# Recurrence woven into the projections, finer address ranges and 256-column slabs in a hybrid layer on eight cores

**Trace summary.** The page is one execution under the profiler, slowest core; times in us unless marked ns, Lnnn a source line. Parts: engine busy times, 40 slices in busy tenths (PEclk is TensorE's granted clock), DMA queues, the critical chain, the costliest instruction groups (busy, mean ns, idle before and its releaser), DMA issues.

```text
span 1946.4 us, 32221 instructions; the slowest of 8 cores (1931.5 to 1946.4 us)
## 1 busy us (share of the span) xinstructions
PE 1780.6 (91%) x13582; PEld 1211.8 (62%) x13582; DVE 512.1 (26%) x893; ACT 492.4 (25%) x907; POOL 150.3 (8%) x108
## 2 busy tenths in 40 slices
PE   0799898999739999899999999999999997999997
PEld 0346576766425545444566666666666676999996
DVE  1307626365563232134311111111111110000004
ACT  2535537375532233331201001001001000110111
POOL 0000110111220200000000000000000000000000
PEclk9899899999859999999899999999999998999998
DMA  9567554766632991053496546645664539454454
GB/s 226 135 128 128 83 72 55 116 102 112 120 86 39 161 129 43 5 130 130 95 139 87 71 61 86 87 62 69 87 82 58 79 71 208 62 74 61 61 82 176
DMA packets 253467, 187.89 MB, mean 97 GB/s; under 512 B 3067, under 2 KB 246139, under 8 KB 249007
## 3 DMA queue, kind: packets, MB, share of 16 engines
q0 software_dynamic: 202048, 111.15, 44.4%
q1 hardware_dynamic: 51277, 74.68, 12.7%
HBM read 270.96 MB, written 27.91 MB: 154 GB/s over the span
## 4 chain that ended last, share of the span: by engine, by line
PE 87%; ACT 4%; DMA 3%; DVE 3%; issue 2%; another core or an unknown queue 1%; DVEq 0%; ACTq 0%; SPq 0%; POOLq 0%
PE PS L603 46%; PE PS L1200 16%; PE PS L1076 6%; PE PS L928 6%; PE PS L487 3%; PE PS L515 3%; PE PS L685 3%; DMA arena<-w_in 2%; PE PS L1220 1%; PE PS L446 1%; DVE arena L851 1%; PE PS L842 1%; ACT arena L772 1%; DMA arena<-xall 0%
## 5 line engine op out<-in xcount | busy, mean ns | idle before, releaser
L603 PE MATMUL PS<-arena 128*128 128x344 bf16 (+4 forms) x6144 | 926.0, 312 | 9.4 <-DVE arena L907 4.5
L603 PEld LDWEIGHTS PS<-arena 128*128 128x128 bf16 x6144 | 598.6, 98 | 318.7 <-issue 11.6
L1200 PE MATMUL PS<-arena 128*128 128x256 bf16 x2816 | 314.4, 275 | 12.8 <-DMA arena<-w_down 12.8
L1200 PEld LDWEIGHTS PS<-arena 128*128 128x128 bf16 x2816 | 277.8, 99 | 47.3 <-issue 12.9
L1159 DVE TENSOR_TENSOR arena<-PS,arena 128x352 bf16<-128x352 f32 (+1 forms) x132 | 68.3, 519 | 543.7 <-PE PS L603 538.1
L1157 ACT ACTIVATE arena<-PS 128x352 f32<-128x352 f32 (+1 forms) x132 | 60.7, 460 | 554.4 <-PE PS L603 554.3
L1076 PE MATMUL PS<-arena 128*128 128x512 bf16 x512 | 114.6, 385 | 0.0
L928 PE MATMUL PS<-arena 128*128 128x512 bf16 x496 | 111.6, 385 | 2.1 <-DVE arena L938 2.1
L1208 ACT ACTIVATE arena<-arena 128x256 bf16<-128x256 f32 x64 | 26.7, 418 | 307.4 <-DVE arena L1206 307.4
L1206 DVE TENSOR_TENSOR arena<-PS,arena 128x256 f32<-128x256 f32 x64 | 27.1, 424 | 276.4 <-PE PS L1200 268.6
L487 PE MATMUL PS<-arena 128*128 128x512 bf16 (+1 forms) x288 | 68.4, 399 | 32.9 <-DMA arena<-w_in 28.4
(11 more groups left out here) (146 smaller groups left out, 1115.9 us busy)
## 6 DMA issues: line engine op xcount, KB each, us to landing
arena<-xall SPq DMA_DIRECT2D x24, 1024.0 KB, 7.0
arena<-w_in POOLq DMA_DIRECT2D x24, 1024.0 KB, 11.4
arena<-w_gate POOLq DMA_DIRECT2D x22, 1024.0 KB, 10.7
arena<-w_up POOLq DMA_DIRECT2D x22, 1024.0 KB, 13.9
arena<-w_down POOLq DMA_DIRECT2D x8, 2816.0 KB, 21.9
arena<-w_in POOLq DMA_DIRECT2D x4, 2048.0 KB, 33.2
arena<-sh SPq DMA_DIRECT2D x16, 512.0 KB, 4.3
shn<-arena SPq DMA_DIRECT2D x16, 512.0 KB, 3.8
```

What stands on the lines that cost most here:

```text
L603: ins = e.matmul(ps(b)[:, 0:n], wv[:, k, m * 128:(m + 1) * 128], src3[:, k, c0:c0 + n], start=(k == 0), stop=(k == 15))
L1200: ins = e.matmul(ps(b)[:, 0:256], hm3[:, k, ti * 128:ti * 128 + 128], wv[:, k, :], start=(k == 0), stop=(k == NFF - 1))
```

**Timings so far.**

- time, median of 3: 1950.16 us (lowest 1949.16)
- profiled execution: 1948.21 us, span of its slowest core 1946.4 us
- spans of the eight cores: 1931.5 to 1946.4 us
- TensorE busy: 1780.6 us, 91% of the span
- VectorE / ScalarE / GpSimd busy: 512.1 / 492.4 / 150.3 us
- TensorE on the chain that ended last: 87%
- TensorE idle, ended by ScalarE at line 327 in three groups: 2.7 + 1.8 + 0.8 us

**Reference program.**

```python
z = _rmsnorm(h, g_mix) @ w_in                  # 2048 -> 6 * 1024 columns
q, f, i, og, ga, gb = split(z)
fgate = lb + (1 - lb) * sigmoid(f)
# group A, per head: S_t = diag(fgate_t) S_{t-1} + (1 - fgate_t) v_t^T,  o_t = S_t^T silu(q_t)
o_a = o * rsqrt(mean(o * o) + EPS) * hgrn_g * silu(og)
# group B: depthwise convolution of width 31 over u, a norm over 8 channel groups
u = ga * sigmoid(gb)
o_b = silu(groupnorm(conv(u, conv_w) + conv_b))
h = h + concat(o_a, o_b) @ w_out
hf = _rmsnorm(h, g_ffn)
h = h + (silu(hf @ w_gate) * (hf @ w_up)) @ w_down      # 5632 inner columns
```

**Patch.**

- Prefix: v and f come in four slabs of 256 columns from the ring of four, instead of two of 512. The 16 samples are put beside the last 16 prefix tokens, so that their v comes from the same matmuls (VS), and the ninth v tile of every head pair is left out. The loads of the core's own tokens are spread over the f slabs.
- `hgrn_bulk`, `recurrence`, `samples` and `conv_front` become generators; `weave` emits the recurrence and the samples of a pair between the projections of the next pair, and those of the last pair between the first three `conv_front`.
- Small buffers of the recurrence and the samples move to other addresses (in the mixed output among others, whose ranges are now tracked per chunk of 520 words), and the hidden activations are tracked per chunk as well.
- The convolution uses two bank pairs (3, 4 and 5, 6) in turn; its diagonals are built two groups ahead and its projections three.
- The copy of the old convolution states starts in the convolution. The output projection opens five banks at first instead of four. Each Y slab of the down product is loaded in the middle of the slab before it; before, all eight at once.

```diff
+            if self.step is not None:
+                c = tag[0] if isinstance(tag, tuple) else tag
+                self.subs[tag] = self.P.reg(self.lo + c * self.step, self.lo + (c + 1) * self.step, self, tag)
+                return self.subs[tag]
...
-        wP = [T(10520 + i * 4096, 4096) for i in range(2)]
         wb = [T(10520 + i * 2048, 2048) for i in range(4)]
...
+        xT8 = T(25080, 256)
+        xT83 = xT8.b.rearrange("p (k t) -> p k t", t=32)
+        VS = T(23536, 512)
...
-        wt0, wv0 = stream_wP(0, 2048)
+        wbi = [0]
+
+        def stream_wb(c0):
+            i = wbi[0] % 4
+            wbi[0] += 1
+            dma("pool", w3(wb[i], 256), w_in_v[:, :, c0:c0 + 256], wr=[wb[i].r], key="wb%d" % i, nb=2.1e6)
+            return wb[i], w3(wb[i], 256)
+
+
+        vslab = [stream_wb(2048)]
         for ti, (t0, n) in enumerate(ptiles):
-            prep(ti, t0, n, xTp3, xTp.s(ti), t0, ti % 2 == 1)
-        op("dve", lambda e: e.tensor_copy(out=indb.b, in_=cst.f[:, C_IND:C_IND + 64]), [cst.r], [indb.r], cost=.2)
-        op("dve", lambda e: e.tensor_copy(out=idcb.b, in_=idc_f), [cst.r], [idcb.r], cost=.2)
+            prep(ti, t0, n, xTp3, xTp.s(ti), t0, False, 2094 if ti == 8 else None)
+            if ti in (0, 2, 4):
+                vslab.append(stream_wb(2048 + len(vslab) * 256))
...
-        for si in range(2):
-            wt, wv = (wt0, wv0) if si == 0 else stream_wP(1, 2560)
+        for si in range(4):
+            wt, wv = vslab[si]
             for ti, (t0, n) in enumerate(ptiles):
                 b = nxt("bulk", BULK)
-
-                def vm(e, b=b, t0=t0, n=n, wv=wv):
+                src, st0, sn, sreg = (xTp3, t0, n, xTp.s(ti)) if ti < 8 else (xT83, 0, 32, xT8.r)
+
+                def vm(e, b=b, st0=st0, sn=sn, wv=wv, src=src):
                     ins = None
                     for k in range(16):
-                        ins = e.matmul(ps(b)[0:n, :], xTp3[:, k, t0:t0 + n], wv[:, k, :], start=(k == 0),
+                        ins = e.matmul(ps(b)[0:sn, 0:256], src[:, k, st0:st0 + sn], wv[:, k, :], start=(k == 0),
                                        stop=(k == 15))
                     return ins
-                op("pe", vm, [wt.r, xTp.s(ti)], px=[b], cost=cpe(512, 16))
+                op("pe", vm, [wt.r, sreg], px=[b], cost=cpe(256, 16))
                 op("act", lambda e, b=b, ti=ti, n=n, si=si: e.activation(
-                    out=Vp3[0:n, ti, si * 512:(si + 1) * 512], in_=ps(b)[0:n, :], func=AF.Copy),
-                   [], [Vp.s((ti, si))], px=[b], cost=cact(512))
+                    out=Vp3[0:n, ti, si * 256:(si + 1) * 256], in_=ps(b)[0:n, 0:256], func=AF.Copy),
+                   [], [Vp.s((ti, si))], px=[b], cost=cact(256))
+                if ti == 8:
+                    op("act", lambda e, b=b, si=si: e.activation(
+                        out=VS.b[0:32, si * 256:(si + 1) * 256], in_=ps(b)[0:32, 0:256], func=AF.Copy),
+                       [], [VS.s(si)], px=[b], cost=cact(256))
...
-        for sf in range(2):
-            wt, wv = stream_wP(sf, 1024 + sf * 512)
-            for m in range(4):
-                h = sf * 4 + m
+        for sf in range(4):
+            wt, wv = stream_wb(1024 + sf * 256)
+            for m in range(2):
+                h = sf * 2 + m
...
-            if sf == 0:
-                for ti, (t0, n) in enumerate(mtiles):
-                    prep(9 + ti, 1040 + t0, n, xT3, xT.s(ti), t0, True)
+            for ti in range(sf * 3, min(sf * 3 + 3, 9)):
+                t0, n = mtiles[ti]
+                prep(9 + ti, 1040 + t0, n, xT3, xT.s(ti), t0, True)
...
-        scm_ = [T(51576, 256), T(51832, 256)]
-        osq_ = [T(52088, 256), T(52344, 256)]
-        orr_ = [T(42312, 512), T(52600, 512)]
-        Snb_ = [T(24065, 512), T(43016, 512)]
+        scm_ = [T(7920, 256), T(8176, 256)]
+        osq_ = [T(7400, 256), T(7656, 256)]
+        orr_ = [T(40968, 512), T(41480, 512)]
+        Snb_ = [T(23024, 512), T(41992, 512)]
...
-            for ti in range(9):
-                c0, n = 30 + ti * 128, 128 if ti < 8 else 16
+                    if bi == 2:
+                        later.append(decay_chain(gp, m))
+                    yield
+            for ti in range(8):
+                c0, n = 30 + ti * 128, 128
...
+        def weave(front, backs):
+            marks = []
+            for (g, at) in backs:
+                marks.append((g, set(at)))
+            i = 0
+            for _ in front:
+                i += 1
+                for (g, at) in marks:
+                    if i in at:
+                        next(g, None)
+            for (g, at) in marks:
+                for _ in g:
+                    pass
+
+        R_AT = [1, 3, 4, 6, 7, 9, 10, 12, 13, 15, 16, 18, 19, 20]
+        S_AT = [5, 11, 17, 22]
         for gp in range(4):
-            hgrn_bulk(gp)
-            if gp:
-                samples(gp - 1)
-            recurrence(gp)
+            weave(hgrn_bulk(gp), [(recurrence(gp - 1), R_AT), (samples(gp - 1), S_AT)] if gp else [])
...
+        def build_diag(g):
             Dg = Dg_[g % 2]
-            op("dve", lambda e: e.tensor_tensor(
-                out=Dg.b.rearrange("p (j c) -> p j c", c=128),
-                in0=idcb.b.unsqueeze(1).to_broadcast([128, 31, 128]),
-                in1=cwh.f[:, g * 31:g * 31 + 31].unsqueeze(2).to_broadcast([128, 31, 128]), op=ALU.mult),
-                [idcb.r, cwh.r], [Dg.r], cost=4.3)
+            for (ja, jb) in ((0, 16), (16, 31)):
+                op("dve", lambda e, ja=ja, jb=jb: e.tensor_tensor(
+                    out=Dg.b.rearrange("p (j c) -> p j c", c=128)[:, ja:jb, :],
+                    in0=idcb.b.unsqueeze(1).to_broadcast([128, jb - ja, 128]),
+                    in1=cwh.f[:, g * 31 + ja:g * 31 + jb].unsqueeze(2).to_broadcast([128, jb - ja, 128]),
+                    op=ALU.mult), [idcb.r, cwh.r], [Dg.s(ja)], cost=2.2)
...
         def conv_back(g):
             u, Dg = ub_[g % 3], Dg_[g % 2]
             D3 = Dg.b.rearrange("p (j c) -> p j c", c=128)
+            b0 = CPAIR[g % 2]
             for hf in range(2):
                 def cv(e, hf=hf):
                     ins = None
                     for j in range(31):
-                        ins = e.matmul(ps(4 + hf), D3[:, j, :], u.b[:, hf * 512 + j:hf * 512 + j + 512],
+                        ins = e.matmul(ps(b0 + hf), D3[:, j, :], u.b[:, hf * 512 + j:hf * 512 + j + 512],
                                        start=(j == 0), stop=(j == 30))
                     return ins
-                op("pe", cv, [Dg.r, u.r], px=[4 + hf], cost=cpe(512, 31))
+                op("pe", cv, [Dg.r, u.r], px=[b0 + hf], cost=cpe(512, 31))
...
+        def fronts(gs, banks_):
+            for g in gs:
+                if g // 2 not in slabs:
+                    a = stream_wb(5120 + (g // 2) * 256)
+                    slabs[g // 2] = a + stream_wb(4096 + (g // 2) * 256)
+                wg, wgv, wa, wav = slabs[g // 2]
+                yield from conv_front(wa, wav, wg, wgv, g % 2, g, banks_)
+
+        build_diag(0)
+        build_diag(1)
+        weave(fronts([0, 1, 2], HB), [(recurrence(3), [1] + list(range(2, 18))), (samples(3), [4, 8, 12, 16])])
+        onorm_samples()
+        cbias()
+        sample_hist()
+        for g in range(8):
+            if True:
+                conv_back(g)
+                if g + 2 < 8:
+                    build_diag(g + 2)
+                if g + 3 < 8:
+                    for _ in fronts([g + 3], HB):
...
+                    scn_op = P.ops[-1]
+                    dma("sp", scn_d[:, 0:29, :], sc[:, 1:30, :], key="scn_copy", nb=1.9e6, wr=[P.named("scn")],
+                        after=[scn_op])
...
+                KA, KB, KC = list(range(12)), [12, 13], [14, 15]
+                b1 = 4
                 for cb in (0, 3, 2, 1):
-                    out_mm(ti, cb, bs[cb], list(range(14)), True, False)
+                    out_mm(ti, cb, bs[cb], KA, True, False)
+                out_mm(1, 0, b1, KA, True, False)
                 for cb in (0, 3, 2, 1):
-                    out_mm(ti, cb, bs[cb], [14, 15], False, True)
+                    out_mm(ti, cb, bs[cb], KB, False, False)
+                out_mm(1, 0, b1, KB, False, False)
+                for cb in (0, 3, 2, 1):
+                    out_mm(ti, cb, bs[cb], KC, False, True)
+                    out_add(ti, cb, bs[cb])
...
-        for cb in range(8):
-            load_Y(cb)
+        load_Y(0)
...
-                down_tile(cb, ti)
+                o_ = down_tile(cb, ti)
+                if ti == 3 and cb < 7:
+                    load_Y(cb + 1, [o_])
...
```

More of the change, by code:

```diff
@@ L61, in named, with op @@
         return self.names[name]
-    def op(self, eng, fn, rd=(), wr=(), px=(), cost=0.3, prio=None, aset=0, key=None, nb=0, ndma=0):
+    def op(self, eng, fn, rd=(), wr=(), px=(), cost=0.3, prio=None, aset=0, key=None, nb=0, ndma=0, after=()):
         o = Op()
@@ L88, in op @@
                     dep(p, False)
```

(112 more changed lines are left out.)

90 lines of the change are left out of this document (45 added, 45 removed).

**After the run.** The changed kernel takes 1849.11 us (median of 4) against 1949.66 us before (median of 4).

The account below looks back on a forecast made before the run. TensorE was taken to bound the kernel, busy 1780.6 of 1946.4 us. Gains of 50 + 20 + 12 + 7 + 7 = 96 us from 1950 gave 1854, stated as 1852 us, range 1812 to 1902.

Parts of the forecast that it names:

- the hole: Last head pair's recurrence, 500 to 600 us: TensorE loses 68 us; weaving in three convolution fronts should recover 50.
- the state chain: Last pair's recurrence: steps through ScalarE and VectorE stay, keeping that stage somewhat longer than its matmuls; 50 of 68 us go.
- shared addresses: Last pair: samples, recurrence and first convolution projections follow each other because they share addresses; 68 us are lost there.
- The convolution: two bank pairs and earlier diagonals, 7 us.: Convolution: idle gaps while one bank pair is normalised before the next group; two pairs and earlier diagonals give about 7 us.
- The start: 20 us from the first slab of half the size.: Wait before the v products, 28.4 us: a half-size first w_in slab lands earlier; 20 us counted despite competing x rows.
- The down product: 12 us.: Wait of 12.8 us for w_down, from eight Y slabs loaded beside it; staged loads should remove 12 us.
- The ninth v tiles: 7 us.: Prefix v: the ninth tiles are 64 of 576 matmuls, a ninth of 68.8 us; leaving them out saves 7 us.
- the allowance for extra DMA issues and waits: Taken off the summed gain: little, for extra DMA issues and waits in the woven pairs; no size given.

**Why the prediction held, and which of its terms did not.**

Predicted were 1852 us, from a sum of 96 us; measured were 1849 us, and by core 1 of the two traces the sum is 116 us. The main cause is the one named first: the hole, in which the last head pair's recurrence and samples ran with little beside them, cost TensorE 74 us and now costs 2. With the program order alone made sequential again the time rose by 34 us, and with a shared bank put back on top by 24 to 28 more. The terms come out as follows.

**The hole: 68 us lost from 500 to 600 us, of which 50 were to go.** Right in kind, too small. Over the whole hole TensorE lost 74 us (480 to 603 us, busy 73.5 us at a mean clock of 0.67) and now loses 2. The prediction kept 18 us for the state chain, the steps that go from TensorE through ScalarE and VectorE and back; interleaved with projections, the chain cost next to nothing, and the longest wait between 480 and 530 us is 0.8 us. The prediction blamed shared addresses for the serial order. That step failed: with the changed kernel's program order alone made sequential, the time rose by 34 us (1870.9 against 1837.0 us), and with the old addresses of four buffers on top it stayed (1870.1 us). What shares the blame is a PSUM bank. With sequential order, old addresses and the recurrence's first transposes back in bank 3, which the samples use, the time was 1898.4 us, 28 more (24 by medians), and the hole cost 76 us, as before the change. So, undone in this order, the weave is worth 34 us and the bank 24 to 28; the bank alone, with the woven order kept, was not tried. The clock is part of this: at a mean of 0.67 the stretch ran partly at the lower of the two levels, 1.2 GHz (from 520 to 570 us the granted clock is 0.50), with TensorE idle 49.6 of 123.1 us; with 1.6 us idle the granted clock is 1.00. The Trainium skill, page "TensorE: Matmul & The Clock Gate" (section "What's actually happening"), says that "the default state is throttled, and activity releases the throttle"; the trace agrees. Woven order on the old addresses was not tried, because the scores would then overwrite convolution inputs still to be read; what the addresses are worth as a condition of the weave stays open.

**The bank order.** The scheduler orders all users of a bank by program order, whichever bytes they touch. The Trainium skill, page "PSUM — Partial Sum Buffer" (section "PSUM bank collisions raise a hardware error"), asks for a guard by bank and quadrant, by bank in the simple version, and not by address, as the hardware does not arbitrate. No run here shows a collision. Program order among the users is this scheduler's own rule; the 24 to 28 us show what it costs when two chains share a bank.

**The convolution: two bank pairs and earlier diagonals, 7 us.** The size came (20 us lost by busy time and clock before, 13 after), but not from the bank pairs. With one pair for all groups the time was 1836.1 us against 1837.0 us. The early projections and diagonals are what is left to explain it, but they were not put back alone. With the order sequential and these edits kept the stage lost only 3 us (187.5 us, busy 184.7 at a clock of 1.00); why the woven order leaves it 13 is open.

**The start: 20 us from the first slab of half the size.** It brought 12: the first v matmul moved from 49.7 to 37.3 us. Half the bytes did not land in half the time. The DMA engines were busy throughout (share about 1), with x rows beside the slab, and the changed kernel asks for four slabs together: when the first had landed, 1.8 MB of slabs had been moved, where one is 1.05 MB. TensorE still waits 21.1 us there, against 28.4 before. The 12 us are not the slab's alone either: before, the copy of the old convolution states, asked for at 3.4 us, went over the same engines, and the change moves it to 582 us. The two were not tried apart.

```profile
scn<-sc SPq DMA_DIRECT2D x1, 1856.0 KB, 26.1
```

The v stage itself took as long as before (87.7 against 86.9 us), at a clock of 0.94 both times.

**The down product: 12 us.** It was 19. Eight Y slabs asked for at once, and nothing else, bring back a wait of 12.85 us and cost 16 us in all (1853.4 against 1837.0 us). The term missed that the next slab then takes 41.2 instead of 38.6 us after the idle time. With all eight Y slabs in flight a w_down slab took 42.8 us to land (median of two), with three of them, asked for one by one, 24.3. The Trainium skill, page "DMA: Bandwidth & Descriptors" (section "Queues, rings and completion order"), says that each DMA engine takes turns between the queues that have work; the slower landing is in line with it, though no run here shows the turns themselves.

**The ninth v tiles: 7 us.** Right: that group of matmuls went from 68.8 to 60.3 us.

**What the sum did not have.** The prefix f stage became 13 us shorter (88.0 to 75.3 us): TensorE's waits for ScalarE at the transposes of the core's own tokens, 8.3 us, fell to 0.4, and the clock rose from 0.90 to 1.00. The loads of these tokens were spread out there and the work on them moved with them; this was read from the traces and not tried alone. Before, then after:

```profile
PE PS L446 <- ACT arena L430: 8.3, 4, 3.2
```

```profile
PE PS L460 <- ACT arena L444: 0.4, 1, 0.4
```

Against it, the output projection became 13 us longer (131.0 to 144.3 us, clock 0.96 to 0.93): two groups' normalisations now stand behind the last convolution matmul, and the projection waits 5.1 us for the last. Moving a bank that one of them shared with the samples gave back 6 us of the whole and left that wait. The remaining suspects are the single bank and buffer of the variance; they were not tried.

That the prediction came within 3 us of the median is luck. The traced execution of the changed kernel took 1837.0 us, 15 less than the forecast, and the sum was 20 us short: 64 us for the stretch from the first own projection to the output projection were 86, the start was 8 too large, the down product 7 too small, and two unforeseen stages of 13 us had opposite signs. The 1852 is also 2 us below the sum's own 1854, where the allowance for extra DMA issues and waits would have put it above.

**What to carry to other kernels.**

Before a serial stretch is put down to one shared resource, list every resource that orders its chains, program order, buffer addresses and PSUM banks, and undo them one at a time: here, in sequential order, freeing four addresses moved the hole without making it smaller, while one bank was worth 24 to 28 us. Where a long chain through three engines must run beside bulk matmuls, emit its steps between the bulk's own, also for the last round, which needs work of the next stage to stand beside it. A load that is not needed for some time is best asked for late: eight of them asked for at once moved the same bytes and cost 16 us here.

**What was not expected of the hardware.**

An idle stretch costs more than its own length: after the 12.85 us wait for w_down the next 352 matmuls took 41.17 us instead of 38.59, and the hole of 50 us idle cost 74 (67 by windows of 5 us), as TensorE's granted clock was lower there (0.50 in the first 3.6 us after that wait, and from 520 to 570 us in the hole). And at the start the DMA engines are full: in the first 50 us their busy share was 0.99 before (core 1, at 225 GB/s) and 1.06 after (core 0, at 209 GB/s), so it mattered which bytes were asked for beside the first slab, and a slab of half the size came 12 us earlier rather than 20, although a copy of 1856 KB was also out of its way.
